# Weighting the transposed x of an SSD chunk in two halves instead of two whole passes

## The diff under test

For the chunks 0 to 7 the two passes over 2048 columns become four over 1024, half by half: the first half of `xdt` and `xdd` stands where `xdd` stood, the second half behind the first product `mt`. The first two state parts of y wait for their own half of `xdd` only. On TensorE the second state part moves behind the second sums, into the next part of the chunk. The state matmuls wait for the second half of `xdd`.

```diff
@@ ssd_off_pe
             if g < 2:
-                e.wait_ge(*dve_ssd.at("xdt", i))
-                e.wait_ge(*(act_ssd.at("sb", i - 1)))
+                e.wait_ge(*dve_ssd.at("xdd", i, g))
+                e.wait_ge(*act_ssd.at("sb", i - 1))
@@ ssd_pe
             if with_y:
                 ssd_seg_pe(e, i, 0)
                 ssd_off_pe(e, i, 0)
-                ssd_off_pe(e, i, 1)
                 yield 1
                 ssd_seg_pe(e, i, 1)
+                ssd_off_pe(e, i, 1)
                 yield 2
                 ssd_y_pe(e, i, 0)
...
-            e.wait_ge(*dve_ssd.at("xdd", i))
+            e.wait_ge(*(dve_ssd.at("xdd", i, 1) if with_y else dve_ssd.at("xdd", i)))
@@ new, and ssd_dve
+        def ssd_x_dve(e, i, k):
+
+            c0, L, dt_ap, w2 = chunk(i)[0:4]
+            heads, cols = slice(16 * k, 16 * k + 16), slice(1024 * k, 1024 * k + 1024)
+            xt3 = xtok_ps.rearrange("p c t -> p (c t)")[:, cols].rearrange("p (h q) -> p h q", h=16)
+            for name, dst, weight in (("xdt", xdt, dt_ap), ("xdd", xdd, w2)):
+                e.tensor_tensor(out=dst[:, cols].rearrange("p (h q) -> p h q", h=16), in0=xt3,
+                                in1=weight[:, heads].unsqueeze(2).to_broadcast([128, 16, 64]), op=ALU.mult).then_inc(*dve_ssd(name, i, k))
+
         def ssd_dve(e, i):
             c0, L, dt_ap, w2 = chunk(i)[0:4]
-            with_y = i >= 0
-            xt3 = xtok_ps[0:L].rearrange("p c t -> p (c t)").rearrange("p (h q) -> p h q", h=32)
             e.wait_ge(*pe_ssd.at("xtok", i))
-            e.tensor_tensor(out=xdd[0:L, :].rearrange("p (h q) -> p h q", h=32), in0=xt3,
-                            in1=w2.unsqueeze(2).to_broadcast([L, 32, 64]), op=ALU.mult).then_inc(*dve_ssd("xdd", i))
-            if with_y:
+            if i < 0:
+                xt3 = xtok_ps[0:L].rearrange("p c t -> p (c t)").rearrange("p (h q) -> p h q", h=32)
+                e.tensor_tensor(out=xdd[0:L, :].rearrange("p (h q) -> p h q", h=32), in0=xt3,
+                                in1=w2.unsqueeze(2).to_broadcast([L, 32, 64]), op=ALU.mult).then_inc(*dve_ssd("xdd", i))
+            else:
+                ssd_x_dve(e, i, 0)
                 e.wait_ge(*pe_ssd.at("cb", i))
                 e.tensor_tensor(out=CBm, in0=bank(0).rearrange("p (g l) -> p g l", g=4),
                                 in1=triL.unsqueeze(1).to_broadcast([128, 4, 128]), op=ALU.mult).then_inc(*dve_ssd("cbm", i))
-                e.tensor_tensor(out=xdt[0:L, :].rearrange("p (h q) -> p h q", h=32), in0=xt3,
-                                in1=dt_ap.unsqueeze(2).to_broadcast([L, 32, 64]), op=ALU.mult).then_inc(*dve_ssd("xdt", i))
-                e.wait_ge(*dve_ssd.at("xdt", i))
                 ssd_off_dve(e, i, 0)
+                e.wait_ge(*dve_ssd.at("cbm", i))
                 ssd_mt_dve(e, i, 0)
+                ssd_x_dve(e, i, 1)
                 ssd_off_dve(e, i, 1)
                 ssd_mt_dve(e, i, 1)
                 ssd_y_dve(e, i, 0)
```

## What the kernel has to compute

```python
def ssd_chunked(x, dt, a, bm, cm):
    ...
    xdt = xf * dtf[..., None]
    ...
    cb = jnp.einsum('bclgn,bcsgn->bclsg', cf, bf)
    m = cb[..., None] * decay
    y_diag = jnp.einsum('bclsgr,bcsgrp->bclgrp', m, xdt)
    decay_end = jnp.exp(a_cs[:, :, -1:] - a_cs)
    states = jnp.einsum('bclgn,bclgr,bclgrp->bcgrpn', bf, decay_end, xdt)
    chunk_decay = jnp.exp(a_cs[:, :, -1])
    ...
    y_off = jnp.einsum('bclgn,bcgrpn,bclgr->bclgrp', cf, s_prev, jnp.exp(a_cs))
    y = (y_diag + y_off).reshape(b, L, SSD_HEADS, SSD_HEADDIM)
```

## Baseline

| | before |
|---|---|
| time, median of three runs | 1449.51 us (1447.92 to 1450.92) |
| profiled execution, its own time | 1447.04 us |
| its span (slowest core) | 1445.5 us |
| spans of the eight cores | 1431.6 to 1445.5 us |
| PE busy (matmul) | 1337.2 us, 93% |
| DVE busy | 825.2 us, 57% |
| ACT busy | 625.6 us, 43% |
| granted TensorE clock, mean of the eight cores | 0.976 to 0.982 |

### One profiled run, no edit

One profiled execution on the slowest core, in us unless ns is written; L12 is line 12 of the kernel. 1 busy time (PEld: TensorE's weight loads), 2 busy tenths in 40 slices (PEclk: granted clock), 3 DMA queues, 4 the chain that ended last, 5 costly groups with the idle time before them and its releaser, 6 DMA issues.

```text
span 1445.5 us, 25256 instructions; the slowest of 8 cores (1431.6 to 1445.5 us)
## 1 busy us (share of the span) xinstructions
PE 1337.2 (93%) x8918; PEld 795.4 (55%) x8918; DVE 825.2 (57%) x1782; ACT 625.6 (43%) x1269; POOL 107.0 (7%) x153
## 2 busy tenths in 40 slices
PE   1799999999998888888999899999999998999996
PEld 1465555666665555544656566665666643444442
DVE  4457785555556665665367986655756265211217
ACT  4468774475545577573455334433443110000004
POOL 0100000000011121120000000000110000000000
PEclk9889999999999999999999999999999999999999
DMA  9846543434122113106558789989997558222225
GB/s 260 172 106 139 119 89 64 74 59 79 43 45 46 30 31 59 30 10 130 113 113 163 146 182 173 199 167 176 201 186 159 117 117 237 59 58 58 59 58 237
DMA packets 72303, 164.98 MB, mean 114 GB/s; under 512 B 4042, under 2 KB 39242, under 8 KB 66804
## 3 DMA queue, kind: packets, MB, share of 16 engines
q0 software_dynamic: 20160, 81.93, 34.8%
q1 hardware_dynamic: 51648, 81.05, 19.2%
q10 hardware_dynamic: 372, 0.38, 0.1%
HBM read 218.48 MB, written 27.32 MB: 170 GB/s over the span
## 4 chain that ended last, share of the span: by engine, by line
PE 73%; DVE 8%; DMA 7%; ACT 5%; issue 4%; SPq 0%; DVEq 0%; ACTq 0%
PE ps L464 51%; PE ps L1295 14%; DMA s_Sf<-scr 2%; DMA s_big<-xs 2%; DMA s_Sf<-xs 2%; ACT s_gi L782 1%; DMA s_post<-sssm 1%; DVE s_post L829 1%; DVE s_gi L844 1%; DMA ssm_smp<-s_post 1%; PE ps L338 1%; PE ps L679 1%; DVE s_post L986 1%; ACT s_Sb L1364 1%; DVE s_Sf L864 1%
## 5 line engine op out<-in xcount | busy, mean ns | idle before, releaser
L464 PE MATMUL ps<-s_big,s_Wp 128*128 128x352 bf16 x4992 | 777.5, 316 | 8.4 <-DVE s_tsb L1150 5.0
L464 PEld LDWEIGHTS ps<-s_big,s_Wp 128*128 128x128 bf16 x4992 | 490.6, 99 | 275.2 <-issue 10.3
L531 DVE SCALAR_TENSOR_TENSOR s_big<-s_big,s_cvec 128x1040 f32<-128x1040 f32 (+1 forms) x132 | 173.2, 1312 | 50.7 <-ACT s_big L505 40.9
L464 PE MATMUL ps<-s_post,s_Wp 128*128 128x512 bf16 x640 | 146.6, 389 | 2.6 <-DVE s_ss L312 2.6
L986 DVE SCALAR_TENSOR_TENSOR s_post<-s_Sf,s_smp_f,s_post 128x128 f32<-128x128 f32 x256 | 88.9, 347 | 79.2 <-DMA s_Sf<-scr 39.6
L443 POOL DMA_DIRECT2D s_Wp<-w_cols x124 | 66.0, 534 | 862.2 <-PE ps L464 825.1
L1295 PE MATMUL ps<-s_Wp,s_gi 128*128 128x512 bf16 x512 | 112.9, 383 | 5.4 <-DVE s_gi L1083 5.4
L1295 PE MATMUL ps<-s_Wp,s_post 128*128 128x512 bf16 x512 | 111.5, 379 | 0.0
L464 PEld LDWEIGHTS ps<-s_post,s_Wp 128*128 128x128 bf16 x640 | 62.9, 100 | 77.6 <-issue 9.8
L1364 ACT ACTIVATE s_Sb<-s_big 128x2048 bf16<-128x2048 f32 x6 | 11.5, 1911 | 205.6 <-DVE s_big L1330 205.6
L975 ACT ACTIVATE s_post<-s_post,s_smp_f 128x128 f32<-128x128 f32 x256 | 86.5, 391 | 25.9 <-DMA s_post<-sssm 18.7
(11 more groups left out here) (231 smaller groups left out, 1281.9 us busy)
## 6 DMA issues: line engine op xcount, KB each, us to landing
s_Wp<-w_cols POOLq DMA_DIRECT2D x124, 512.0 KB, 7.3
ssm_smp<-s_post SPq DMA_DIRECT2D x16, 1024.0 KB, 11.2
s_Wp<-w_out POOLq DMA_DIRECT2D x7, 2048.0 KB, 13.5
s_gi<-xs SPq DMA_DIRECT2D x12, 1024.0 KB, 8.7
s_Sf<-scr SPq DMA_DIRECT2D x16, 512.0 KB, 13.8
s_big<-xs SPq DMA_DIRECT2D x6, 1024.0 KB, 23.9
y_own<-s_big SPq DMA_DIRECT2D x6, 1024.0 KB, 3.9
s_Sf<-xs SPq DMA_DIRECT2D x2, 1024.0 KB, 15.1
```

The lines of the kernel that those rows point to most:

```text
L464: ins = e.matmul(bank(bk)[:, 0:c1 - c0], lhsT=Wslot[s][:, kt, :], rhs=src[:, kt, c0:c1], start=(kt == 0), stop=(kt == 15))
L531: e.scalar_tensor_tensor(out=acc[rb][:, lo:hi], in0=raw[rb][:, i + lo:i + hi], scalar=cw(i, ct), in1=acc[rb][:, lo:hi], op0=ALU.mult, op1= ...
```

## Measured

Run time went up by 2.4%.

With the change the kernel took 1483.2 us (1481.0 and 1485.4) where the kernel before took 1449.2 us: the ratio is 1.0238, 95% interval 1.0212 to 1.0263, so some 34 us slower. (Comparisons leave out executions in which the cores of one die ran at a much lower clock than the others.)

A forecast was written before the change was run, and what follows sets the result against it. The chunk stage was taken as bound by TensorE's program order and ScalarE's decay exponentials. Eight chunks at 2.9 us, 23 us, less some 3 us, gave +20 us on 1449.5: 1469.5 us, range 1461 to 1475.

The forecast's parts named there:

- a gap of 2.9 us in nearly every chunk: Chunk stage, TensorE: second state part waits for second half weightings after the first product; next projection block starts 2.9 us later.
- no gain from the earlier start: Chunk stage: TensorE starting without the 1.19 us wait on x only waits longer for ScalarE's exponentials; no gain counted.
- The strongest way to the other side: Chunk stage: second half hides in VectorE's idle 3.85 us, 11.2 us of waits vanish, 1438.5 us; chance of faster 0.04.
- the sum: Chunk stage: eight chunks of 2.9 us, 23 us, less some 3 us: +20 us on 1449.5 us.
- the first chunk: First chunk: its wait on x of 3.2 us is set against the new delay, within some 3 us taken off.
- Weights arriving during the stage: After the last chunk: weights that arrive meanwhile return part of the loss, within the same some 3 us.

## Afterwards

### Why the prediction was wrong

**The main cause.** The change puts the second half of the weighted x behind the first masked product, and TensorE's second state part, which waits for it, in front of a projection block that doesn't need it. TensorE's waits in the chunk stage grew from 22.4 to 41.9 us, 19.5 us, and its busy time for the same work from 183.2 to 197.7 us, 14.6 us, because the granted clock fell to 0.50 behind those waits. Together that is 34.1 us; the measured times are 34.0 us apart, 1483.2 against 1449.2 us.

**Right: a gap of 2.9 us in nearly every chunk.** The prediction said that two half weightings of about 1.15 us each would follow the first product and hold TensorE, so that the next projection block starts 2.9 us later. In the trace the halves take 1.22 and 1.21 us, TensorE waits 2.16 to 2.58 us for them in each of the eight chunks, and with both waits filled by extra matmuls, which keep the clock up, the chunks that hold a full set of projection blocks take 30.4 us where they took 27.4.

**Right: no gain from the earlier start.** The prediction held that removing the wait on x would only lengthen the wait for ScalarE's exponentials. With the second half moved ahead of the first product the wait on x fell from 11.2 to 0.5 us and the wait for the exponentials rose from 11.2 to 21.1 us; the kernel took 1450.6 us, as before. The strongest way to the other side, in which the 11.2 us of waits vanish (given as 1438.5 us; 1449.5 less 11.2 is 1438.3), was therefore not there. One name is wrong in this step: what waited for x before, and now needs only the first half, is the first state part, not the second.

**Wrong: the sum priced the gaps at the full clock.** The prediction took one gap of 2.9 us for each of the eight chunks, 23 us, less 3 us. That counts only the time in which TensorE stands still; the slower matmuls behind a gap stood at nothing in the sum, without a reason, and they cost 14.6 us. In every chunk the clock fell to half: the state part behind the wait took 0.59 instead of 0.38 us, and the projection block after it 3.75 to 4.90 us instead of 2.55. The size of this missing term is shown directly: with both waits filled with extra matmuls, the stall kept, the clock stayed at 1.00 and the kernel took 1468.9 us, where without them it took 1483.2. So the missing term is 14 us. That 1468.9 meets the predicted 1469.5 so closely is partly luck, because the filling also speeds up a block that was slow in the kernel before.

That block could have warned. In the first chunk of the kernel before, TensorE waits 3.16 us for x, and the projection block behind it runs at a granted clock of 0.50:

```profile
456.61 1.01 PE L692 MATMUL ps<-s_Sb,s_post 128*128 128x512 bf16 x2 [3.16 <-DVE s_gi L844]
457.42 4.90 PE L464 MATMUL ps<-s_big,s_Wp 128*128 128x352 bf16 x16
```

In the full chunks after it, waits of 1.19 and 1.04 us stood apart, with a projection block of 2.55 us between them, and the granted clock was 1.00; the change joins one to the other (2.63 us) and adds a second of 2.2 to 2.6 us close behind.

The Trainium skill, TensorE: Matmul & The Clock Gate, section HAM oscillation — how this bites in real kernels, describes a loop in which TensorE's wait in each tile sends it back to the low clock, so that every tile pays for it anew. The waits in that loop are longer than the 2.2 to 2.6 us here, so the section gives the pattern and no price for this case. The trace agrees with the pattern: the granted clock fell to 0.50 in all eight chunks.

**Small: the first chunk and what follows.** The first chunk was to come out about even, its new gap of 2.9 us standing for an old wait on x of 3.2 us. Its waits did: 3.16 us before, 0.43, 0.20 and 2.58 us after. It still took 1.0 us less (29.2 instead of 30.2 us), because the slow block behind them took 3.90 instead of 4.90 us; with the waits filled that block took 2.55 us and the chunk 2.6 us less than before. Weights arriving during the stage were to return part of the loss later; the rest of the kernel took 782.0 us before and 786.6 us after, so no return is seen.

**What is not shown.** With the second half ahead of the first product, or with the state part behind the projection block, the kernel took 1450.6 us and 1453 to 1461 us, and the granted clock in the middle of the stage was 0.94 and 0.91 instead of 1.00. That the single longer wait on ScalarE does this is read from their timelines; no run filled that wait alone. Why the clock fell behind such a wait in some chunks and not in others stays open.

### What to carry to other kernels

An operand split in two helps only if the second part lands before its consumer's turn: here it stood behind a wait of 5.2 us on another engine, and 2.4 us of VectorE work that would have fitted into that idle time held TensorE instead. Even with the second part in time nothing was gained here (1450.6 us), because the exponentials were the next thing that TensorE had to wait for. On an engine that works in order, a wait belongs behind the independent work, not ahead of it: moving one matmul of each chunk behind the projection block took back some 27 of 34 us. And when gaps on TensorE are joined or lengthened, work out the time also with the matmuls behind them at half speed: here that was 14 us on top of about 20.

### What the runs showed of the hardware

Waits of 1.19 and 1.04 us parted by a block of 2.55 us left the granted clock at 1.00. One wait of 2.63 us in the same place, when the wait on x was gone, was followed in one chunk by matmuls of 0.58 instead of 0.38 us: nearly the same idle time cost clock once it stood in one piece. It does not do so each time: with the state part moved behind the projection block, one chunk with waits of 2.63 and 0.44 us kept a granted clock of 1.00, and its block took 2.55 us; in the next chunk, with the same two waits, the block took 4.21 us.

And extra matmuls, 14 in each wait, whose result is thrown away, made the kernel 14 us faster than the waits left empty.
